# RWKV: one copy of the turned receptance and removal factors, and another order in the last query groups

## What was changed

`arT` becomes one copy. VectorE writes it behind the recurrence that still reads it: at step 9 slot 1 of chunks 0 to 8, at step 14 slot 0 of chunks 0 to 13, and at step 15, ahead of kaT and beT, slot 1 of chunks 9 to 15 and slot 0 of chunks 14 and 15. Every reader drops the index of the copy.

In the projection stage the 64 sample rows of query half 0 are normalised behind the last group's sums instead of beside its second pair of tiles. Each turn of that half waits for the normalisation of its own tile alone. ScalarE forms the roots of half 1 behind the nine copies of half 0, and the second memory query's square behind the nine copies of half 1.

```diff
-        arT = st.sb("arT", [P, 2, NCHUNK, 2, CH])
+        arT = st.sb("arT", [P, NCHUNK, 2, CH])
...
-                                           arT[d, p % 2, n, :, :].rearrange("p c t -> p (c t)"), start=True, stop=True)
+                                           arT[d, n, :, :].rearrange("p c t -> p (c t)"), start=True, stop=True)
...
-                ar = arT[:, q % 2]
+                ar = arT[:, :]
...
                 if n == 9:
...
-                    nc.vector.tensor_tensor(ar[:, 0:NPC, 1, :], chunks(rT), dec[:, :, 1:CH + 1], ALU.mult)
+                    nc.vector.tensor_tensor(ar[:, 0:9, 1, :], chunks(rT)[:, 0:9, :], dec[:, 0:9, 1:CH + 1], ALU.mult)
...
                 if n == 14:
                     kkc = kkT.rearrange("p (n t) -> p n t", t=CH)
-                    nc.vector.scalar_tensor_tensor(out=ar[:, 0:NPC, 0, :], in0=kkc[:, 0:NPC, :], scalar=-1.0, in1=dec[:, :, 0:CH],
+                    nc.vector.scalar_tensor_tensor(out=ar[:, 0:NPC - 2, 0, :], in0=kkc[:, 0:NPC - 2, :], scalar=-1.0, in1=dec[:, 0:NPC - 2, 0:CH],
                                                    op0=ALU.mult, op1=ALU.mult)
...
                 if n == 15:
+                    kkc = kkT.rearrange("p (n t) -> p n t", t=CH)
+                    nc.vector.tensor_tensor(ar[:, 9:NPC, 1, :], chunks(rT)[:, 9:NPC, :], dec[:, 9:NPC, 1:CH + 1], ALU.mult)
+                    nc.vector.scalar_tensor_tensor(out=ar[:, NPC - 2:NPC, 0, :], in0=kkc[:, NPC - 2:NPC, :], scalar=-1.0,
+                                                   in1=dec[:, NPC - 2:NPC, 0:CH], op0=ALU.mult, op1=ALU.mult)
                     nc.vector.tensor_tensor(kaT[:, :], kaT[:, :], dinv[:, :], ALU.mult)
...
+        LAST_ORDER = (2, 3, 0, 1)
...
             def turn_tile(g, n):
                 j = NTILE * g + n
                 r = rows_of(n)
-                if n == 0:
+                if g == 2:
+                    pe.wait_ge(rot_ready, CHUNKS * g + (CHUNKS if n == NT else 1 + LAST_ORDER.index(n % ROWS)))
+                elif n == 0:
                     pe.wait_ge(rot_ready, CHUNKS * (g + 1))
...
-            roots(3)
             for n in range(NTILE):
                 turn_out(2, n)
+            roots(3)
             act.wait_ge(summed, 1)
             nc.scalar.activation(two[:, :], two[:, :], ACT.Exp).then_inc(exp_ready, 1)
             mem.act(act, 0)
             mem.gain_weights(act, 3)
-            mem.act(act, 1)
             for n in range(NTILE):
                 turn_out(3, n)
-            for m in range(2, 6):
+            for m in range(1, 6):
                 mem.act(act, m)
...
-                        if m == 1:
+                        if m == 1 and i < LAST:
                             tile_norm(g, NT, 1)
                     if m == ROWS - 1 and i < LAST:
                         factors(i + 1)
                     sums(i, m)
+            tile_norm(2, NT, 1)
             reduced(3, NTILE - 2)
             reduced(3, NTILE - 1)
             norm_begins(3)
```

More of the change, by code:

```diff
@@ L1002, in recurrence @@
                         for d, to in zip(half, other):
-                            mm = pe.matmul(bank[d, 0, 0:HS], arT[d, p % 2, n, 0, :], x[d, :], start=False, stop=True)
+                            mm = pe.matmul(bank[d, 0, 0:HS], arT[d, n, 0, :], x[d, :], start=False, stop=True)
                             if n != 8:
-                                pe.matmul(bank[to, 1, at:at + HS], arT[d, p % 2, n, 1, :], x[d, :], start=True, stop=False)
+                                pe.matmul(bank[to, 1, at:at + HS], arT[d, n, 1, :], x[d, :], start=True, stop=False)
                     mm.then_inc(r_mm, 1)
@@ L1372, in _ @@
                         for c in range(2):
-                            ins = nc.vector.tensor_tensor(masked[:, c, :, :], own_cols, bcast(arT[:, p % 2, NPC, c, :].unsqueeze(1), [P, B, NS]),
+                            ins = nc.vector.tensor_tensor(masked[:, c, :, :], own_cols, bcast(arT[:, NPC, c, :].unsqueeze(1), [P, B, NS]),
                                                           ALU.mult)
@@ L2507, in _ @@
                 first_factor(i)
-                order = (2, 3, 0, 1) if i == LAST else (0, 1, 2, 3)
+                order = LAST_ORDER if i == LAST else range(ROWS)
                 for m in range(ROWS):
```

## The program it belongs to

```python
def wkv_scan(s0, r, decay, k, v, kk, a):
    def step(s, inp):
        r_t, w_t, k_t, v_t, kk_t, a_t = inp
        sa = jnp.einsum("bhij,bhj->bhi", s, -kk_t)
        s = (s * w_t[:, :, None, :] + sa[..., None] * (kk_t * a_t)[:, :, None, :]
             + v_t[..., None] * k_t[:, :, None, :])
        return s, jnp.einsum("bhij,bhj->bhi", s, r_t)
...
k, v = jnp.split(rms_norm(h, g) @ w_kv, [W_DIFF], axis=-1)
k = rope(rms_norm(k.reshape(bsz, t, DIFF_HEADS, 2, DIFF_HD), k_g), pos)
...
q, mem_q, gate = jnp.split(xn @ w_in, [W_DIFF, W_DIFF + W_MEM], axis=-1)
q = rope(rms_norm(q.reshape(bsz, t, DIFF_HEADS, 2, DIFF_HD), q_g), pos)
```

## Baseline

| | us |
|---|---|
| median of 3 runs | 2064.04 (2063.15 to 2068.04) |
| the profiled execution's own time | 2063.73 |
| its span, first to last instruction | 2061.8 |
| PE busy | 1913.0 (93%) |
| DVE busy | 963.0 (47%) |
| ACT busy | 635.9 (31%) |
| mean granted clock of TensorE | 0.98 |

### Its profile

The page is one execution under the profiler, slowest core; times in us unless marked ns, Lnnn a source line. Parts: engine busy times, 40 slices in busy tenths (PEclk is TensorE's granted clock), DMA queues, the critical chain, the costliest instruction groups (busy, mean ns, idle before and its releaser), DMA issues. The chain is left out here.

```text
span 2061.8 us, 44985 instructions
## 1 busy us (share of the span) xinstructions
PE 1913.0 (93%) x19534; PEld 1313.7 (64%) x19534; DVE 963.0 (47%) x2083; ACT 635.9 (31%) x1499; POOL 305.5 (15%) x286
## 2 busy tenths in 40 slices
PE   6999989999999899997998999989999899799997
PEld 3577575675756757654444699975556566566664
DVE  4354373553735537323314466574133788633332
ACT  6323222222222222122215313232323566511111
POOL 0100030120300303020001010100010566201110
PEclk9999999999999999999999999999999999899998
DMA  8010010000100101008002120210200100667662
GB/s 289 18 37 5 20 34 23 28 29 22 34 23 15 42 22 34 23 17 302 17 7 111 62 96 32 96 52 10 82 32 11 62 1 1 241 202 232 218 207 77
DMA packets 53944, 147.70 MB, mean 72 GB/s; under 512 B 11588, under 2 KB 21124, under 8 KB 52469
## 3 DMA queue, kind: packets, MB, share of 16 engines
q1 hardware_dynamic: 43764, 103.97, 14.9%
q0 software_dynamic: 9984, 40.87, 5.7%
HBM read 123.58 MB, written 21.24 MB: 70 GB/s over the span
## 5 line engine op out<-in xcount | busy, mean ns | idle before, releaser
L772 PE MATMUL psum<-xT,rw_w 128*128 128x384 f32 (+1 forms) x1152 | 401.6, 487 | 0.0
L772 PEld LDWEIGHTS psum<-xT,rw_w 128*128 128x128 f32 x1152 | 205.8, 190 | 115.6 <-issue 10.9
L1368 DVE SCALAR_TENSOR_TENSOR rwkv_xs<-psum,rwkv_pc,rwkv_xsc 128x64 f32<-128x64 f32 x90 | 25.5, 284 | 225.2 <-PE psum L1033 225.2
L740 POOL DMA_DIRECT2D out<-rwkv_s x6 | 5.8, 962 | 638.3 <-ACT rwkv_out_p L1178 638.3
L1156 ACT COPY rwkv_r_sb<-psum 128x64 f32<-128x64 f32 x96 | 20.4, 212 | 258.3 <-PE psum L1003 255.9
L1625 PE MATMUL psum<-xT,gate_w 128*128 128x384 f32 (+1 forms) x288 | 95.6, 481 | 1.9 <-PEq L169 1.9
L1549 PE MATMUL psum<-xT,y_r 128*128 128x512 f32 (+1 forms) x180 | 87.1, 617 | 8.3 <-DMA y_r<-gated 8.3
L2901 PE MATMUL psum<-V,yT 128*128 128x512 f32 x192 | 92.7, 604 | 0.0
L3103 ACT COPY xT<-psum 128x384 f32<-128x384 f32 x64 | 30.6, 477 | 169.1 <-PE psum L3012 169.0
L3137 DVE COPY xT<-psum 128x384 f32<-128x384 f32 x64 | 35.6, 556 | 95.1 <-PE psum L3012 95.0
L1625 PEld LDWEIGHTS psum<-xT,gate_w 128*128 128x128 f32 x288 | 53.3, 192 | 34.6 <-issue 8.4
(11 more groups left out here) (514 smaller groups left out, 4159.9 us busy)
## 6 DMA issues: line engine op xcount, KB each, us to landing
kp<-in_cache_k SPq DMA_DIRECT2D x64, 384.0 KB, 4.0
xT<-in_cache_v POOLq DMA_DIRECT2D x48, 384.0 KB, 4.2
rw_w<-in_w_in SPq DMA_DIRECT2D x28, 512.0 KB, 3.6
gate_w<-in_cache_v POOLq DMA_DIRECT2D x16, 384.0 KB, 4.7
front_w<-in_mem_w_kv SPq DMA_DIRECT2D x2, 2048.0 KB, 14.3
x_rows<-in_x_p SPq DMA_DIRECT2D x8, 512.0 KB, 14.0
h<-in_x_p SPq DMA_DIRECT2D x8, 512.0 KB, 12.8
residual<-h POOLq DMA_DIRECT2D x8, 512.0 KB, 2.9
```

The costliest lines, as they stand in the source:

```text
L772: mm = pe.matmul(out, w[:, load % 2, k, :], xT[:, k, a:b], start=(k == 0), stop=(k == KC - 1))
```

## A guess before measuring

TensorE, busy for 93% of the span, was taken as the bound. Terms of -6.4 us (query groups' order) and +1.2 (one arT copy) gave -5.2, a median of 2058.9 us, range 2055.9 to 2063.0.

## Timing with the edit

About level: a run takes 0.17% less time than it did.

The changed kernel takes 2061.64 us (median of 15 runs, 2058.01 to 2064.44), the kernel before 2065.13 in the same session (15 runs, 2061.99 to 2068.30). The ratio is 0.9983, interval 0.9975 to 0.9991: 3.5 us less, between 1.9 and 5.2. That is a gain, but one inside the 0.3% that the prediction had called no change.

A forecast was written before the change was run, and what follows sets the result against it.

The forecast's parts named there:

- The class with 0.70: Whole kernel: neither faster nor slower than before by over 0.3%; chance 0.70.
- The narrower forecast of 2058 to 2060.5: Whole kernel: measured time between 2058 and 2060.5 us; chance 0.45.
- the rival with 2061.4: Between pairs VectorE becomes the bound, 3.75 us; or late roots leave only 3.8 us of projection-stage gain; chance 0.22.
- seams: Five passages between pairs, last state update to first product: about 3.95 us each, not 3.71; +1.2 us together.
- First half: One copy of arT: 0.75 us more VectorE work a pair ahead of beT, +1.2 us in all.
- The cover: Between pairs, VectorE ends beT 0.57 us before TensorE reads it; subtracted from the added work, leaving 0.24 us each.
- Second half: New order of the last query groups in the key, value and query stage: -6.4 us, bounds 3.8 to 7.35.
- the naming of the cores: Last query groups: sample rows' normalisation and the roots' move named as the two cores of the 6.4 us gain.
- The second core: Last query groups: the prediction named the roots behind the nine copies, starting half 1's normalisation 3.8 us earlier.
- The clock rival: New waits between pairs lower TensorE's granted clock, 1.7 us lost at each of five: +3.3 us, 2067.3; chance 0.05.
- The sum of -3.0: Whole change if two table switches made the roots last over 5.3 us: projection-stage gain only 4.2, total -3.0 us.

The follow-up runs named there:

- the small rest: Changed kernel with all but chunk 15 of both late arT writes moved from step 15 to step 14: ratio 0.9969, 2054.43 us.
- two and four times: Changed kernel with its two step-15 writes of arT done twice (ratio 0.9982) or four times (ratio 1.0045, 2070.70 us).
- the second half alone: Kernel before with only the new order of the last query groups, two copies of arT kept: ratio 0.9965, 2055.11 us.

## Looking back

### Why the prediction was right, and where it was not

- **The time.** 2058.9 was forecast with a range of 2055.9 to 2063.0, on the footing of a 2064.04 median, so -5.2 us. Measured -3.5 [-1.9, -5.2] and, repeated, -4.9. The class with 0.70, within 0.3%, came. The narrower forecast of 2058 to 2060.5 was missed by the 2061.64 itself and reached at its edge by the ratio (0.9983 of 2064.04 is 2060.5). By the time alone the rival with 2061.4 would fit as well; seams of 3.94 and a stage of 6.5 us less rule it out.
- **First half.** Seams 3.94 against a forecast 3.95; five of them +1.1 against +1.2. The cover read from two rows, 0.57 us, was right from both sides: work below it was free (the small rest), work above it was paid (two and four times, in both traces; in the times only four times showed).
- **Second half.** Forecast -6.4, in the traces -6.2 to -6.9 in each kernel that has all of it. The details hold: no idle time ahead of row pair 2, 4.24 us at the turns of half 0 (forecast 4.2), normalisation of half 1 4.0 us earlier (3.8) and 25.70 us ahead of the memory query's square (25.7). That ScalarE's time decides is borne out by the second half alone: TensorE reached the turns of half 1 there 2.7 us later in the stage (279.29 us against 276.62) and the stage took 320.66 all the same.
- **The step that failed** is the naming of the cores: "the sample rows' normalisation behind the last sums, and the roots behind the nine copies". The roots' move is worth 0.0. The prediction's own chain held roots and copies in series ahead of the normalisation; exchanging two links of a series moves neither its end nor what follows. The second core is the second square, which the prediction carried as the step from 3.8 to 6.4, 2.6 us: by itself it is worth 3.0.
- **The clock rival** at the seams did not come in the change, where TensorE waits 0.2 us: the recurrent stage from 270 to 400 us keeps a granted clock of 1.00. It came at two of five seams once the wait was 2.6 us. The price, 1.7 us, was the one read from the earlier trace rows. One reason given against it was too strong: that waits of up to 2.0 us left the clock at 1.00. The row named for it covers 270 to 400 us, with waits of up to 1.6. Over all traces the recurrent stage has ten waits of 1.83 to 1.98 us at TensorE's matmuls, and behind four the clock fell, here to 0.57 in the kernel before, run again, after 1.98 us (columns as in the earlier trace rows):

```profile
434.00:438.00 4.00, 4.00 (x144) 4.00 (x142) 2.62 (x6) 1.33 (x4) 0.14 (x1) 0.57 0.03 8
```

  The Trainium skill, "TensorE: Matmul & The Clock Gate" (HAM oscillation), has a loop that waits some 3 to 5 us for a transfer in every turn begin each at the slow clock; here, with 2.64 us at each seam, it was two seams of five.
- **The roots' length.** From the first load to the next instruction they take 3.1 us again (1392.51 to 1395.62). The Trainium skill, "ScalarE: Activation LUTs" (What ACT_TABLE_LOAD costs), puts a switch at about 2.66 us; by that, an estimate, two switches would make them over 5.3. The trace differs, and the measurement decides. The sum of -3.0 that the prediction gave by that page fell with the same step: roots of any length stand in series ahead of the normalisation in both kernels, so their length drops out of the difference (argued from the chain, not run).
- **Left open.** The levels of one and the same kernel summed to 146.27 and 152.71 us. The list of waits puts part of it on "issue" at L934 and L919, 10.4 + 9.9 us in the first trace of the change and 10.5 + 6.9 in its second, which names no releaser. They don't follow beT's lateness (150.0 us with the writes done twice, 147.5 with four times). Nor was it settled why writing twice, whose cost stands in its trace, did not show in the times.

### What to carry to other kernels

When several moves are made in one list, first draw what each feeds: two steps that a later one both needs, on one engine, can change places for nothing, while a step that only others need far later is worth its length and its wait. Read the cover of a late operand from two rows at the place where it is consumed, since the price is zero below it and full above it. Where executions of one kernel differ by more than the change, read each part from barrier to barrier in several traces before crediting or blaming the change for the whole.

### What the hardware showed that was not expected

- The same idle time does not always cost the clock. TensorE stood for 2.64 us at five like seams of one execution, and the granted clock fell behind two of them. Behind the barrier of the next stage, after 1.90 us, the same 32 matmuls took 12.25 us in the change, at a granted clock of 0.86, and in ten other traces; in three they took 10.56 us, among them, at 1.00, the kernel with the second half alone:

```profile
1459.58 10.56 PE L1625 MATMUL psum<-xT,gate_w 128*128 128x384 f32 x32 [1.90 <-PEq L169]
```

- A wait at the turns of half 1 went with a slower stretch every time. In the change TensorE reached them ahead of the copies, stood 3.06 us, and the stretch ran at a granted clock of 0.80; with the roots back ahead it came later, stood 0.24 us at most at a time, and ran at 1.00. Over all traces ten with a wait of 2.24 to 3.07 us there, the kernel before among them, show 0.77 to 0.80; four with at most 0.88 us show 1.00. Window rows of the changed kernel, then of the kernel with the roots back:

```profile
1421.40:1429.90 8.50, 5.25 (x29) 3.71 (x27) 1.30 (x2) 6.96 (x17) 2.48 (x2) 0.80 0.00 0
```

```profile
1417.50:1422.30 4.80, 4.00 (x29) 2.73 (x27) 1.29 (x1) 3.46 (x8) 0.00 (x0) 1.00 0.00 0
```

- A gain of 6.5 us that shows in the stage of every trace that has it is hard to see in 2060 us: levels that range over 6.4 us in one kernel and clock losses of 1.7 us in other stages are of its size.
